# Two attention workers of a Trainium2 kernel put in step: scores issued together, outputs issued together, a period of 20 batches

## Chip, core and metric

One NeuronCore of a Trainium2 (trn2) chip runs the whole program. The metric is device time in microseconds (us), the median of the runs shown; lower is better.

## What is computed

The reference runs two transformer-like blocks over 256 tokens of width 2048, in float32. The change touches one part of the first block, the sliding-window attention with 16 query heads, 4 key/value heads, head width 64, blocks of 128 tokens and a sink logit per head:

```python
h = rms_norm(x, g_mix_pre)
proj = h @ w_in                       # q, k, v, and the columns of the other branches
aq, ak = rotary(aq), rotary(ak)
scores = where(valid, (aq @ ak^T) * 64**-0.5, -inf)     # a window of 128 keys
probs = softmax(concat([scores, sink]))[..., :-1]
y_attn = probs @ av
```

`y_attn` goes on, through `w_attn_branch`, to a product that is gated and summed with a second branch (a gated recurrence), and then through an output projection, a gated feed-forward and a second block.

## The kernel before, in words

**The stream.** Nearly all the work of the kernel is one long stream of weight tiles, cut into 1804 batches of four 128x128 tiles. The program numbers them as ticks. `Plan` (L222) lays out the order: in the first block the batches 0 to 15, 16 to 31 and 32 to 47 are three "quarters" `qkv` (keys and values, then two quarters of queries), 48 to 79 the groups `hf` 0 to 3 and `hq` 0 to 3 (four batches each), 80 to 95 the quarter `hi` 0, 96 to 127 `hf` and `hq` 4 to 7, 128 to 143 `hi` 1. Every float32 weight is split in two parts: ScalarE copies a batch of it, rounded, to `hi` (`half`, L1074, traced as L1079), VectorE takes the rest, `lo = raw - hi` (`low_half`, L1643, traced as L1633). TensorE multiplies both parts: the `hi` matmuls with 512 moving columns, then the `lo` ones.

**Ticks and look-ahead.** Each engine walks through the ticks in order. At tick t ScalarE makes `hi` of batch t + 5 and VectorE `lo` of batch t + 5 (`LOOK` is 5); both rings hold six batches (`SPL`), so `hi` of batch b waits until TensorE is through with batch b - 6. TensorE at tick t first issues whatever is due on its agenda and then batch t (L1032 to L1044).

**The agenda.** All other work is written as Python generators that say at which tick they go on (`yield at + n`); `Agenda.run` (L325) issues what is due at a tick in the order in which it was registered. Groups of the stream are registered before attention. On ScalarE and VectorE the agenda comes before the split of batch t + 5 at the ticks in `URGENT` (L1052: the last two of each quarter, and all from 48 on), after it elsewhere. A finished group at tick g.last + 1 has a copy (L1085, ScalarE), a sum and a scaling (VectorE); one tick later `hf` has two sigmoids (ScalarE, L1142 and L1143) and two multiplications (VectorE), `hq` has one of each.

**Attention.** Eight items x = 0 to 7 (two pairs of heads each) are shared by two workers: `attention(0)` has x = 0, 2, 4, 6, `attention(1)` has 1, 3, 5, 7. Each worker has its own two PSUM banks (3 and 4, or 5 and 6), its own score buffer `a_s` and transposed buffer `a_pt`. For one item, with ticks counted from the item's start:

- TensorE (L727), +0: scores, four matmuls of 64 rows, two at a time on the two row halves of the array; each float32 matmul is two instructions.
- VectorE (L2185), +1: scale and mask (L2202), row maxima (L2207, L2208), three small ones with the sink. This is called the max block below.
- ScalarE (L1446), +3: four exponentials with their sums and one for the sink (L1457, L1459).
- VectorE, +6: sum, reciprocal, two multiplications. This is called the probability block.
- TensorE, +10: six transposes (L750).
- ScalarE, +11: two copies to `a_pt` (L1463).
- TensorE, +13: outputs, six matmuls of 64 output rows, two at a time on the two column halves (L758 to L762).
- ScalarE, +14: copy to `HS` (L1468); VectorE, +14: its low part (`lower`, L2229), which frees the bank for the worker's next scores.

In the timeline the scores are traced as `64*128`, the outputs as `128*64` and nearly everything else as `128*128`. Worker 0 starts at tick 38, worker 1 at tick 47, and each has a period of 18 ticks. The query quarter that ends at tick 47 is rotated by VectorE at ticks 46 and 47 (L1694) and transposed by TensorE at ticks 51 and 55 (L672). The recurrence `hgrn` starts at ticks 121 and 193 (`HG`, L594) and uses the same banks.

Of the kernel before, what the change touches and what calls it, by code (L numbers as in the profile page):

```python
# [51 lines left out]
AQ, AK, AV, HQ, HF, HI, HG, GA, GB = 0, 1024, 1280, 1536, 2560, 3584, 4608, 5632, 7680  # L52
# [280 lines left out]
def program(nc, d, out):  # L333

    plan = Plan()
    by = plan.by
    ctx = ExitStack()
    with ctx:
# [251 lines left out]
            return max(after_root(g) + 1, gate.last + after_root(gate) + int(x) - g.last)  # L590


        ATT, ATT_STEP = [by["qkv", 1].last + 7, by["qkv", 1].last + 16], 18
        HG = [ATT[1] + 4 * ATT_STEP + 2, ATT[1] + 4 * ATT_STEP + 74]  # L594

        HG_TURN = by["hg", 1].last + 4
        IDX, IDX_STEP, TOP_STEP = by["iq", 0].last + 12, 2, 2
# [17 lines left out]
        def tensor(eng, counting=False):  # L615
            on, agenda = On(eng, counting), Agenda()
# [110 lines left out]
            def attention(w):  # L727
                b = [2 * w + 3, 2 * w + 4]
                for k, x in enumerate(range(w, 8, 2)):
                    at = k * ATT_STEP  # L730
                    if k:
                        yield at
                    gp, j = x // 4, x % 4
                    on.wait_ge(laid, "over")
                    on.wait_ge(laid, (by["qkv", 1 + gp].g, 1))
                    for i in range(2):
                        clear(b[i])
                    for q0, kn, o in queries:
                        for i, keys in enumerate((a_ka, a_kb)):
                            row = 64 * ((j + i) % 2)  # L740
                            half = slice(row, row + 64)
                            t = mm(bank[b[i]][:, o:o + kn], a_qa[2 * gp + i][j // 2][half, q0:q0 + P],
                                   keys[j // 2][half, 0:kn], True, True)
                            if q0:
                                t.then_inc(a_pe.next((x, "scores", i)), 1)
                    yield at + 10
                    on.wait_ge(a_dve, (x, "probs"))
                    for i in range(2):
                        for m, c in enumerate((0, P, 2 * P)):
                            t = eng.transpose(bank[b[i]][:, m * P:(m + 1) * P], a_s[w][:, i, c:c + P], ident)  # L750
                        t.then_inc(a_pe.next((x, "turned", i)), 1)
                    yield at + 13
                    on.wait_ge(a_act, (x, "laid"))
                    on.wait_ge(t_act, (by["qkv", 0].g, 1))
                    v0, v1 = (a_vt[:, m, 64 * j:64 * j + 64] for m in range(2))
                    o = [bank[b[0]][64 * i:64 * i + 64, 0:T] for i in range(2)]
                    for i in range(2):
                        mm(o[i][:, 0:P], v0, a_pt[w][:, i, 0:P], True, True)  # L758
                    for i in range(2):
                        mm(o[i][:, P:T], v0, a_pt[w][:, i, P:2 * P], True, False)  # L760
                    for i in range(2):
                        t = mm(o[i][:, P:T], v1, a_pt[w][:, i, 2 * P:3 * P], False, True)  # L762
                    t.then_inc(a_pe.next((x, "out")), 1)
                    free[b[0]] = [(ready, ("attention", 2 * j + gp))]
                    free[b[1]] = [(a_act, (x, "laid"))]
# [171 lines left out]
                agenda.at(NORM_AT[name] + (5 if name == "mix" else 2), spread_root(name))  # L937
            agenda.at(TABLE, table())
            for w in range(2):
                agenda.at(ATT[w], attention(w))  # L940
                agenda.at(HG[w], hgrn(w))
                agenda.at(DSA[w], latent(w))
            agenda.at(IDX, index())
# [127 lines left out]
        def scalar(eng, counting=False):  # L1071
            on, agenda = On(eng, counting), Agenda()
# [373 lines left out]
            def attention(w):  # L1446
                sc = small[:, 40 + 16 * w:56 + 16 * w]
                nm, sm, es = (sc[:, 4 * i:4 * i + 4] for i in range(1, 4))
                b = [2 * w + 3, 2 * w + 4]
                for k, x in enumerate(range(w, 8, 2)):  # L1450
                    at = k * ATT_STEP
                    yield at + 3
                    on.wait_ge(a_dve, (x, "max"))
                    for h in range(2):
                        for i in range(2):
                            part = a_s[w][:, h, parts[i]]
                            eng.activation(part, part, ACT.Exp, bias=nm[:, i * 2 + h:i * 2 + h + 1],  # L1457
                                           accum_out=sm[:, i * 2 + h:i * 2 + h + 1])
                    eng.activation(es, es, ACT.Exp).then_inc(a_act.next((x, "exp")), 1)  # L1459
                    yield at + 11  # L1460
                    for i in range(2):
                        on.wait_ge(a_pe, (x, "turned", i))
                        t = eng.copy(a_pt[w][:, i, :], bank[b[i]][:, 0:3 * P])  # L1463
                    t.then_inc(a_act.next((x, "laid")), 1)
                    yield at + 14
                    c = 2 * (x % 4) + x // 4
                    on.wait_ge(a_pe, (x, "out"))
                    eng.copy(HS[:, c, 0:T], bank[b[0]][:, 0:T]).then_inc(upper.next(("attention", c)), 1)  # L1468
# [114 lines left out]
            agenda.at(by["wout", 1].last, p_split(0))  # L1583
            agenda.at(by["down1", (3, 1)].last + 2, p_split(1))
            for w in range(2):
                agenda.at(ATT[w], attention(w))
                agenda.at(HG[w], hgrn(w))
                agenda.at(DSA[w], latent(w))
            agenda.at(IDX, index())
# [39 lines left out]
        def vector(eng, counting=False):  # L1629
            on, agenda = On(eng, counting), Agenda()  # L1630
# [554 lines left out]
            def attention(w):  # L2185
                sc = small[:, 40 + 16 * w:56 + 16 * w]
                st, nm, sm, es = (sc[:, 4 * i:4 * i + 4] for i in range(4))
                b = [2 * w + 3, 2 * w + 4]
                s = a_s[w]

                def by_half(a):
                    return a.rearrange("p (i h) -> p i h", i=2)

                for k, x in enumerate(range(w, 8, 2)):
                    at = k * ATT_STEP
                    yield at + 1
                    gp, j = x // 4, x % 4
                    if k:
                        on.wait_ge(a_pe, (x - 2, "turned", 1))
                    for i in range(2):  # L2200
                        on.wait_ge(a_pe, (x, "scores", i))
                        stt(s[:, i, :], bank[b[i]][:, 0:3 * P], 0.125, const("sw"), ALU.mult, ALU.add).then_inc(  # L2202
                            a_dve.next((x, "scores", i)), 1)
                    on.wait_ge(a_dve, (x, "scores", 1))
                    if k:
                        on.wait_ge(a_act, (x - 2, "exp"))
                    eng.tensor_reduce(st[:, 0:2], s[:, :, parts[0]], AX.X, ALU.max)  # L2207
                    eng.tensor_reduce(st[:, 2:4], s[:, :, parts[1]], AX.X, ALU.max).then_inc(a_dve.next((x, "own")), 1)  # L2208
                    a = PCOL["sinks"][0] + 4 * j + 2 * gp
                    sk = prm[:, a:a + 2].unsqueeze(1).to_broadcast([P, 2, 2])  # L2210
                    on.wait_ge(a_dve, (x, "own"))
                    tt(by_half(st), by_half(st), sk, ALU.max).then_inc(a_dve.next((x, "sink")), 1)
                    on.wait_ge(a_dve, (x, "sink"))
                    ts(nm, st, -1.0, None, ALU.mult).then_inc(a_dve.next((x, "minus")), 1)
                    on.wait_ge(a_dve, (x, "minus"))
                    tt(by_half(es), by_half(nm), sk, ALU.add).then_inc(a_dve.next((x, "max")), 1)
                    yield at + 6
                    on.wait_ge(a_act, (x, "exp"))
                    tt(sm, sm, es, ALU.add).then_inc(a_dve.next((x, "sum")), 1)
                    on.wait_ge(a_dve, (x, "sum"))  # L2220
                    eng.reciprocal(sm, sm).then_inc(a_dve.next((x, "over")), 1)
                    on.wait_ge(a_dve, (x, "over"))
                    for i in range(2):
                        part = s[:, :, parts[i]]
                        t = tt(part, part, sm[:, 2 * i:2 * i + 2].unsqueeze(2).to_broadcast([P, 2, P * (i + 1)]), ALU.mult)
                    t.then_inc(a_dve.next((x, "probs")), 1)
                    yield at + 14
                    c = 2 * j + gp
                    lower(HS[:, c, :], bank[b[0]][:, 0:T], ("attention", c))  # L2229

# [203 lines left out]
            agenda.at(by["wout", 1].last + 1, p_split(0))  # L2434
            agenda.at(by["down1", (3, 1)].last + 2, p_split(1))
            for w in range(2):
                agenda.at(ATT[w], attention(w))
                agenda.at(HG[w], hgrn(w))
                agenda.at(DSA[w], latent(w))
            agenda.at(IDX, index())  # L2440
# [159 lines left out]
        @block.tensor  # L2600
        def _(eng):
            tensor(eng)
# [130 lines left out]
```

## Time and profile before

| | |
|---|---|
| median of 3 runs | 2639.42 us (2638.59 to 2639.8) |
| the profiled execution, its own time | 2639.12 us |
| its span, first to last instruction | 2637.3 us |
| granted TensorE clock, mean | 0.999 of full speed |
| VectorE, ScalarE busy over the span | 68%, 56% |

The span leaves out 1.8 us around the instructions. TensorE's weight loads are listed apart from its matmuls (PEld beside PE). Matmuls overlap in the pipeline, so the duration of a row of them is longer than the time to the next row: what a row costs is read from start to start. On the other engines the next start is the better measure as well, since neighbours overlap a little.

### The profile page before, as it was taken

The numbers are of one execution on the slowest core, as the hardware profiler recorded it, in microseconds if no ns is written. First come the engines' busy times: TensorE is split into PE (matmuls) and PEld (weight loads), VectorE is DVE, ScalarE is ACT, GpSimd is POOL, SyncE is SP. The second block draws the span as 40 slices with busy tenths as digits, with TensorE's granted clock in tenths as the row PEclk, the third lists the DMA queues.
The fourth block names the chain that finished last, engine by engine and source line by source line (L and its number), as shares of the span: only waits on it lengthen the run. The fifth ranks groups of instructions, "written<-read, shape, count | busy, mean of one in ns | idle before, by whom it ended". The sixth has DMA issues, their size and how long they took to land.

```text
span 2637.3 us, 36558 instructions
## 1 busy us (share of the span) xinstructions
PE 2619.0 (99%) x13002; PEld 2195.3 (83%) x13002; DVE 1792.8 (68%) x3281; ACT 1477.4 (56%) x2854; POOL 38.8 (1%) x56
## 2 busy tenths in 40 slices
PE   9999999999999999999999999999999999999998
PEld 7888888888788888888887888888888888888887
DVE  7877566565655555555557678765698768866875
ACT  7775555455644444444447665554666546655654
POOL 0000000000000000000003000000000000000000
PEclk9999999999999999999999999999999999999999
DMA  8455547666655765565555555555556565566554
GB/s 284 147 166 161 183 147 240 193 207 192 193 191 185 211 204 191 190 193 189 190 180 184 171 165 187 173 157 167 180 183 193 191 190 186 191 192 191 186 191 160
DMA packets 136806, 492.95 MB, mean 187 GB/s; under 512 B 15704, under 2 KB 16216, under 8 KB 135856
## 3 DMA queue, kind: packets, MB, share of 16 engines
q1 hardware_dynamic: 134064, 480.04, 57.0%
q0 software_dynamic: 2272, 10.31, 1.2%
q8 instruction: 103, 1.69, 0.3%
q14 instruction: 79, 0.65, 0.1%
q10 hardware_dynamic: 288, 0.26, 0.0%
HBM read 488.44 MB, written 4.21 MB: 187 GB/s over the span
## 4 chain that ended last, share of the span: by engine, by line
PE 96%; DVE 1%; DMA 1%; ACT 1%; issue 0%; SPq 0%; DVEq 0%; ACTq 0%
PE bank L620 95%; DMA raw<-in_ws_mix 1%; PE bank L659 0%; DVE lo L1633 0%; PE bank L714 0%; DVE X L1636 0%; ACT sq_t L1184 0%; PE bank L750 0%; DVE arena L1633 0%; ACT hi L1079 0%; DVE XS L1636 0%; DVE arena L1636 0%; PE bank L911 0%; PE bank L879 0%; PE bank L683 0%
## 5 line engine op out<-in xcount | busy, mean ns | idle before, releaser
L1633 DVE TENSOR_TENSOR lo<-raw,hi 128x512 fp32r<-128x512 f32 x1804 | 1232.8, 691 | 762.7 <-ACT hi L1079 606.4
L1079 ACT CAST hi<-raw 128x512 fp32r<-128x512 f32 x1804 | 1103.8, 619 | 872.3 <-PE bank L620 852.6
L620 PE MATMUL bank<-hi,XS 128*128 128x512 f32 x3008 | 837.5, 392 | 4.6 <-DVE XS L1636 3.1
L620 PEld LDWEIGHTS bank<-hi,XS 128*128 128x128 f32 x3008 | 557.8, 188 | 123.0 <-ACT hi L1079 6.8
L620 PE MATMUL bank<-XS,hi 128*128 128x512 f32 x2224 | 614.1, 397 | 0.2 <-DVE XS L1636 0.2
L620 PE MATMUL bank<-hi,HS 128*128 128x512 f32 x1968 | 551.3, 391 | 0.0
L620 PE MATMUL bank<-lo,XS 128*128 128x512 f32 x1504 | 486.6, 389 | 0.0
L620 PEld LDWEIGHTS bank<-hi,HS 128*128 128x128 f32 x1968 | 366.8, 188 | 75.8 <-ACT hi L1079 1.3
L620 PEld LDWEIGHTS bank<-XS,hi 128*128 128x128 f32 x2224 | 380.4, 189 | 57.6 <-issue 2.9
L620 PEld LDWEIGHTS bank<-XS,lo 128*128 128x128 f32 x2224 | 341.1, 189 | 47.3
L620 PE MATMUL bank<-XS,lo 128*128 128x256 f32 x2224 | 354.0, 281 | 0.0
L620 PEld LDWEIGHTS bank<-lo,XS 128*128 128x128 f32 x1504 | 282.3, 188 | 59.5
L620 PE MATMUL bank<-lo,HS 128*128 128x512 f32 x984 | 324.7, 389 | 0.0
L620 PEld LDWEIGHTS bank<-lo,HS 128*128 128x128 f32 x984 | 184.7, 188 | 39.2 <-DVE lo L1633 0.4
L1085 ACT COPY tmp_t<-bank 128x256 f32<-128x256 f32 x147 | 54.0, 373 | 82.5 <-PE bank L620 82.4
L1636 DVE SCALAR_TENSOR_TENSOR u_t<-u_t,prm 128x255 f32<-128x255 f32 (+1 forms) x176 | 84.9, 483 | 8.9
L1301 ACT ACTIVATE u_t<-u_t,prm 128x256 f32<-128x256 f32 x88 | 53.0, 602 | 44.9 <-DVE u_t L1633 44.9
L620 PE MATMUL bank<-arena 128*128 128x128 f32 (+4 forms) x560 | 70.4, 297 | 0.0
L620 PEld LDWEIGHTS bank<-arena 128*128 128x128 f32 (+2 forms) x560 | 57.5, 180 | 8.3 <-issue 2.4
L1633 DVE TENSOR_TENSOR u_t<-bank,tmp_t 128x256 f32<-128x256 f32 x112 | 47.3, 422 | 16.6 <-ACT tmp_t L1085 16.6
L1633 DVE TENSOR_TENSOR arena<-arena 128x256 f32<-128x256 f32 (+7 forms) x110 | 51.2, 507 | 0.6
L1633 DVE TENSOR_TENSOR u_t<-u_t,r_t 128x256 f32<-128x256 f32 x104 | 44.2, 425 | 3.6
(202 smaller groups left out, 996.0 us busy)
## 6 DMA issues: line engine op xcount, KB each, us to landing
raw<-in_ws_ffn SPq DMA_DIRECT2D x528, 512.0 KB, 3.5
raw<-in_ws_mix SPq DMA_DIRECT2D x338, 512.0 KB, 3.5
raw<-in_ws_ple SPq DMA_DIRECT2D x35, 512.0 KB, 4.2
arena<-in_gains POOLq DMA_DIRECT2D x4, 1024.0 KB, 6.5
X<-in_xt POOLq DMA_DIRECT2D x1, 2048.0 KB, 12.4
t5rows<-t5row POOLq DMA_DIRECT2D x8, 256.0 KB, 4.5
out<-arena SPq DMA_DIRECT2D x8, 256.0 KB, 2.6
X<-in_x SPq DMA_DIRECT2D x7, 256.0 KB, 4.7
```

Source lines behind the costliest of these rows:

```text
L620: return eng.matmul(o, l, r, start=start, stop=stop, skip_group_check=True)
L1079: eng.copy(hi[:, b % SPL, :], raw[:, u % RAW, part * BW:(part + 1) * BW]).then_inc(halved.next(b), 1)
L1085: eng.copy(low(g), bank[g.bank][:, T:2 * T]).then_inc(copied.next(g.g), 1)
L1301: eng.activation(v, tile(g.u[0]), ACT.Identity, scale=col("cw", 176 + j), bias=col("cb", j)).then_inc(curved.next((g.g, "v")), 1)
L1633: return eng.tensor_tensor(o, a, b, op)
L1636: return eng.scalar_tensor_tensor(out=o, in0=a, scalar=s, in1=b, op0=op0, op1=op1)
```

## The change

Both workers start at the same tick, and the period is 20 ticks. Worker 1's max block, exponentials, probability block, transposes and the copies to `a_pt` come four ticks after worker 0's (`ATT_LAG`). The outputs of both move to +17, their copies and low parts to +18. The start of `hgrn` is written in other terms; by the batch numbers it is at ticks 121 and 193 as before. With the start at tick 38, items 0 and 1 have their scores at 38, items 2 and 3 at 58, then 78 and 98; transposes are at 48 and 52, outputs at 55, copies at 56, and so on every 20 ticks. No instruction is added or removed.

```diff
-        ATT, ATT_STEP = [by["qkv", 1].last + 7, by["qkv", 1].last + 16], 18
-        HG = [ATT[1] + 4 * ATT_STEP + 2, ATT[1] + 4 * ATT_STEP + 74]
+        ATT, ATT_STEP, ATT_LAG = by["qkv", 1].last + 7, 20, (0, 4)
+        HG = [ATT + 4 * ATT_STEP + 3, ATT + 4 * ATT_STEP + 75]
...
-                    yield at + 10
+                    yield at + 10 + ATT_LAG[w]
                     on.wait_ge(a_dve, (x, "probs"))
...
-                    yield at + 13
+                    yield at + 17
                     on.wait_ge(a_act, (x, "laid"))
...
-                    yield at + 3
+                    yield at + 3 + ATT_LAG[w]
                     on.wait_ge(a_dve, (x, "max"))
...
-                    yield at + 11
+                    yield at + 11 + ATT_LAG[w]
...
-                    yield at + 14
+                    yield at + 18
                     c = 2 * (x % 4) + x // 4
                     on.wait_ge(a_pe, (x, "out"))
...
-                    yield at + 1
+                    yield at + 1 + ATT_LAG[w]
                     gp, j = x // 4, x % 4
...
-                    yield at + 6
+                    yield at + 6 + ATT_LAG[w]
                     on.wait_ge(a_act, (x, "exp"))
...
-                    yield at + 14
+                    yield at + 18
                     c = 2 * j + gp
```

On all three engines `agenda.at(ATT[w], attention(w))` becomes `agenda.at(ATT, attention(w))`.

## Rows read from the trace of the kernel before

**Rows 1.** The page: busy time, share of the span and instructions of each engine.

```profile
PE 2619.0 (99%) x13002; PEld 2195.3 (83%) x13002; DVE 1792.8 (68%) x3281; ACT 1477.4 (56%) x2854; POOL 38.8 (1%) x56
```

**Rows 2.** The page: the chain that ended last, share of the span by engine.

```profile
PE 96%; DVE 1%; DMA 1%; ACT 1%; issue 0%; SPq 0%; DVEq 0%; ACTq 0%
```

**Rows 3.** Timeline of PE, one scores burst between batches: start us, us, what.

```profile
105.10 0.64 PE L620 MATMUL bank<-XS,lo 128*128 128x256 f32 x4
...
106.50 0.63 PE L620 MATMUL bank<-XS,lo 128*128 128x256 f32 x4
107.07 0.93 PE L620 MATMUL bank<-arena 64*128 64x128 f32 x8
...
108.96 0.63 PE L620 MATMUL bank<-XS,lo 128*128 128x256 f32 x4
```

**Rows 4.** The same burst in shorter windows: matmuls still to come at each start.

```profile
107.28 0.71 PE L620 MATMUL bank<-arena 64*128 64x128 f32 x6
...
107.39 0.60 PE L620 MATMUL bank<-arena 64*128 64x256 f32 x4
...
107.61 0.38 PE L620 MATMUL bank<-arena 64*128 64x256 f32 x2
```

**Rows 5.** Timeline of PE, one burst of outputs between batches.

```profile
113.81 0.64 PE L620 MATMUL bank<-XS,lo 128*128 128x256 f32 x4
114.38 0.88 PE L620 MATMUL bank<-arena 128*64 128x128 f32 x12
...
116.22 0.63 PE L620 MATMUL bank<-XS,lo 128*128 128x256 f32 x4
```

**Rows 6.** Timeline of PE, the six transposes of item 1 between batches.

```profile
93.65 0.64 PE L620 MATMUL bank<-XS,lo 128*128 128x256 f32 x4
94.13 0.82 PE L750 MATMUL bank<-cst,arena 128*128 128x128 f32 x6
94.70 1.17 PE L620 MATMUL bank<-XS,hi 128*128 128x512 f32 x4
```

**Rows 7.** Timeline of VectorE: item 1's probability block, splits, a group's sum, item 2's max block.

```profile
91.50 0.16 DVE L1633 TENSOR_TENSOR small<-small 128x4 f32<-128x4 f32 x1
...
91.91 1.03 DVE L1633 TENSOR_TENSOR arena<-arena,small 128x256 f32<-128x256 f32 x2
92.86 1.89 DVE L1633 TENSOR_TENSOR lo<-raw,hi 128x512 fp32r<-128x512 f32 x3
94.66 0.42 DVE L1633 TENSOR_TENSOR u_t<-bank,tmp_t 128x256 f32<-128x256 f32 x1
...
95.46 0.68 DVE L1633 TENSOR_TENSOR lo<-raw,hi 128x512 fp32r<-128x512 f32 x1
...
96.93 1.01 DVE L1636 SCALAR_TENSOR_TENSOR arena<-bank,cst 128x384 f32<-128x384 f32 x2
...
99.51 1.29 DVE L1633 TENSOR_TENSOR lo<-raw,hi 128x512 fp32r<-128x512 f32 x2
```

**Rows 8.** Timeline of ScalarE: a group's sigmoids, table load, item 2's exponentials, split, a copy.

```profile
95.58 0.42 ACT L1142 ACTIVATE arena<-u_t 128x256 f32<-128x256 f32 x1 [1.87 <-DVE u_t L1633]
...
96.21 0.61 ACT L1079 CAST hi<-raw 128x512 fp32r<-128x512 f32 x1
...
98.11 1.28 ACT L1457 ACT_TABLE_LOAD   x1
99.63 0.40 ACT L1457 ACTIVATE arena<-arena,small 128x128 f32<-128x128 f32 x1 [0.24 <-DVE small L1633]
...
101.50 0.60 ACT L1079 CAST hi<-raw 128x512 fp32r<-128x512 f32 x1
102.01 0.36 ACT L1085 COPY tmp_t<-bank 128x256 f32<-128x256 f32 x1
```

**Rows 9.** Timeline of VectorE: rotation of the first token half of the last query quarter.

```profile
76.06 1.54 DVE L1636 SCALAR_TENSOR_TENSOR arena<-bank,cols,arena 128x512 f32<-128x512 f32 x3 [0.91 <-PE bank L620]
...
78.24 0.69 DVE L1633 TENSOR_TENSOR lo<-raw,hi 128x512 fp32r<-128x512 f32 x1
```

More of the change, by code:

```diff
@@ L939, in tensor @@
             for w in range(2):
-                agenda.at(ATT[w], attention(w))
+                agenda.at(ATT, attention(w))
                 agenda.at(HG[w], hgrn(w))
@@ L1585, in scalar @@
             for w in range(2):
-                agenda.at(ATT[w], attention(w))
+                agenda.at(ATT, attention(w))
                 agenda.at(HG[w], hgrn(w))
@@ L2436, in vector @@
             for w in range(2):
-                agenda.at(ATT[w], attention(w))
+                agenda.at(ATT, attention(w))
                 agenda.at(HG[w], hgrn(w))
```

## The prediction

> **What bounds the kernel now.** I read the busy times first: TensorE (PE) is busy for 2619.0 of 2637.3 us [rows 1], and the chain of waits that ended last is 96% PE [rows 2]. So only two things can move the time: fewer microseconds in PE's own stream, or a wait of PE for something that is late. Everything here lies in the stretch from about 62 to 190 us. There I went through PE's timeline from start to start, and then held VectorE's and ScalarE's timelines against it.
>
> A batch costs PE 1.40 us undisturbed (105.10 to 106.50, the starts of two successive rows of low matmuls) [rows 3]; in the quarters I use 1.37. With one scores burst in between it is 2.46 (106.50 to 108.96), so a burst costs 1.06 [rows 3]. Inside it the pairs start at 107.07, 107.28, 107.39 and 107.61 [rows 3, 4]: a 128-column pair runs at 0.11 and a 256-column pair at 0.22 once it is flowing. The outputs make 2.41 of a batch, so 1.01 [rows 5]. The transposes, which leave the array at 128*128, cost about 0.57 (94.13 to 94.70) [rows 6], no more than six steps of about 0.1: only the changes of shape cost extra.
>
> **What it removes.** A second item's scores behind the first need 0.11 + 0.11 + 0.22 + 0.22 = 0.66 instead of 1.06: 0.40 saved, four times, 1.6 us. A second item's outputs are six pairs of 128 columns, 6 x 0.11 = 0.66 instead of 1.01: 0.35, four times, 1.4 us. Together **-3.0 us**. The bounds: nothing per merged burst if the change of item drains the array as a change of shape does (0), and -3.3 if the first pair's slow 0.21 goes as well. I take 3.0, since the pairs inside a burst already change bank and row half at full pace. The transposes stay 0.57 each. Where the transposes of the last query quarter met the outputs of item 0 (tick 51), they now meet those of items 0 and 1 (tick 55): the same. DMA issues and SP's and POOL's queues are not moved; `hgrn` starts at its old ticks. TensorE's order of groups is unchanged.
>
> **What it adds: VectorE and ScalarE get two items at once.** Prices from start to start: probability block 1.36 until the queue goes on, 1.44 until its end (91.50 to 92.94); one split by VectorE 0.60 (three in 1.80); a group's sum and scaling 0.80 (94.66 to 95.46), 0.92 until the sigmoid starts; max block 2.58 (96.93 to 99.51) [rows 7, 8]. On ScalarE: two sigmoids 0.63, a table load 1.28 (I count 1.30), an item's exponentials 1.87 (99.63 to 101.50), a split 0.51, a copy 0.36 [rows 8]. Today's margin is small: item 1's probabilities end at 92.94 and PE wants them at 94.13, 1.2 us later [rows 6, 7].
>
> Items 2 and 3 (scores at tick 58). Worker 0's max block at tick 59 is early enough: the splits have caught up by then. But ScalarE's tick 61 now holds, in this order, the sigmoids of group `hf` 2, a table load, worker 0's exponentials, and the split of batch 66; before, that load was fetched while ScalarE had time (it began at 98.11, the max block ended at 99.51) [rows 7, 8]. VectorE waits for that split and then has worker 1's max block *ahead* of worker 0's probabilities. Counted from the start of batch 59's low matmuls: they end 0.64; copy 0.36, 1.00; sum and scaling 0.92, 1.92; sigmoids 0.63, 2.55; load 1.30, 3.85; exponentials 1.87, 5.72; split of batch 66 on ScalarE 0.55, 6.3; two splits on VectorE 1.2, 7.5; worker 1's max block 2.58, 10.1; split 0.6, 10.7; sum of `hf` 3 0.8, 11.5; probabilities 1.44, **12.9**. PE is at the transposes (tick 68) after eight batches and 0.48, at **11.7**: it waits **1.2**. Worker 1: from the sum of `hf` 3 at 11.6 sigmoids 0.63, load 1.30, exponentials 1.87, split 0.5 (15.9), three splits on VectorE 1.85, sum 0.8, probabilities 1.44: 20.0. PE, at 13.0 after its wait, needs 0.57, 1.48 and three batches of 1.40: 19.3. It waits **0.8**. The outputs at tick 75 find both copies about 0.2 early.
>
> Items 4 and 5 (tick 78): the same chain, but after it the quarter `hi` has no sum (-0.8), and `hq` one sigmoid (-0.3), while PE's batches are 0.2 shorter in all: **0.4**, and worker 1 in time.
>
> Items 6 and 7 (tick 98): as items 2 and 3, but the last table was the exponentials', so the sigmoids of tick 101 need a load too. ScalarE is free for it at 1.00 + 0.51, so it ends at 2.8 instead of 1.92: 0.9 later. **2.1 + 0.8**.
>
> Items 0 and 1 (tick 38), counted from the scores. VectorE: max block from 4.5 to 7.1; exponentials to 9.0; splits of 47 and 48 to 10.8; worker 1's max block to 13.4; a split; worker 0's probabilities to 15.4. PE's transposes are due after 1.52 + 1.52, six batches of 1.37 and six half batches (ticks 45 to 47, one token half each): 15.4, so about 0.1. Then VectorE has a split (16.0), the rotation of the last query quarter, 2.18 per half [rows 9], a split between: 21.0. Today it stands ready and waits 0.91 for PE there [rows 9]; now it comes late. PE wants to transpose the rotated queries at 20.3: 0.7. Worker 1's probabilities follow, 0.1. Together **0.9**.
>
> The waits add up to 0.9 + 2.0 + 0.4 + 2.9 = **6.2 us**. Behind a waiting transpose stands the whole stream, so each costs its length; the splits, gated by PE, slip along with it. Their bounds: below, 1.7, if each of the eight blocks comes 0.8 sooner than I count; above, 10, if each is 0.5 later. The profiled execution: 2639.1 - 3.0 + 6.2 = 2642.3; the median stands 0.3 above it, so **2642.6 us**, +0.12%. A measurement of this kernel can tell about 0.2% (5.3 us) from no change, so this counts as none.
>
> One rule would make it worse. On the rows a table load takes 1.28 and ends at 99.39; the exponentials start at 99.63, after 0.24 that the trace puts to VectorE, not to the load [rows 8]. The Trainium skill (ScalarE: Activation LUTs, What ACT_TABLE_LOAD costs) adds a drain of about 1380 ns to the 1283 ns, 2.66 us a switch. By that page the six exposed loads on these chains would make the sum some 8 us more, 2651. The trace agrees with its 1283 and shows no such drain behind the load, so I keep the row; 0.01 of the longer chains' chance is for it.
>
> **Rivals.**
> *The waits do not come* (the blocks find gaps, PE's queue hides them): then 3.0 is left, 2636.4. For it: VectorE is busy for 68% and ScalarE for 56% [rows 1], and each late block is late by little over 1 us. Against it: in-order queues, and a margin of 1.2 us today. With half the waits it is 2639.5.
> *The banks are late* (slower by over 0.2%). The next scores need both items' low parts (L2229), which now come in the same tick, two ticks ahead of the scores instead of four, behind two copies on ScalarE. By the same counting they are ready some 0.8 us before PE asks. If ScalarE's copies come over 0.8 late, PE waits at the scores of ticks 58, 78 and 98; if it is by 1.3 each time, that is 3.9 more: 2646.5, and a wait there pushes nothing else forward.
> *It does not pack*: if PE drains between the two items of a burst, the 3.0 goes: 2645.6. Against it the even starts [rows 4].
>
> **How the numbers follow.** The forecast (waits of 3.5 to 8 us) has 0.56, waits that nearly vanish 0.22, late banks or longer chains 0.17, no packing 0.05. The forecast and the vanishing waits lie within 0.2%, as does no packing in part with fewer waits; over 5.3 us slower needs waits of over 8.3: 0.20 with the upper end of the forecast. Over 5.3 us faster has no source, since the bursts give 3.3 at most: 0.02 for what I don't see. The range reaches from the full gain, 2636.3, to the late banks, 2647.
>
> **What would show it.** Right: scores rows of x16 and output rows of x24, four each, with 1.7 of extra time; PE idle ahead of L750 with VectorE as its releaser, at ticks 68, 72, 88, 108 and 112, and ahead of L683 at tick 51. Wrong: no idle time on PE between 62 and 190 us (then the first rival), idle time ahead of the 64*128 scores (the second), or a merged burst that costs 2 us (the third).

## The result, and the profile after

The changed kernel takes 2645.78 us (median of 18 runs, 2643.81 to 2647.24); the kernel before, in the same comparison, 2639.43 (18 runs). The ratio is 1.0022, 95% interval 1.0015 to 1.0028: slower by 6.35 us, 0.24%. The prediction said 2642.6, range 2636.3 to 2647.

The page's busy times and the chain's shares by engine, which answer to [rows 1, 2]:

```profile
PE 2620.2 (99%) x13002; PEld 2198.1 (83%) x13002; DVE 1792.4 (68%) x3281; ACT 1477.2 (56%) x2854; POOL 38.7 (1%) x56
...
PE 95%; DVE 3%; ACT 1%; issue 1%; DMA 1%; SPq 0%; DVEq 0%; ACTq 0%
```

The span went from 2637.3 to 2644.0, PE's busy time by only 1.2: the rest is PE waiting, and two points of the chain passed to VectorE.

**What was saved.** PE's timeline around the outputs of items 2 and 3 and the scores of items 4 and 5, which answers to [rows 3, 5]:

```profile
125.27 0.63 PE L620 MATMUL bank<-XS,lo 128*128 128x256 f32 x4
125.83 1.53 PE L620 MATMUL bank<-arena 128*64 128x128 f32 x24
...
128.32 0.64 PE L620 MATMUL bank<-XS,lo 128*128 128x256 f32 x4
...
131.12 0.63 PE L620 MATMUL bank<-XS,lo 128*128 128x256 f32 x4
131.69 1.58 PE L620 MATMUL bank<-arena 64*128 64x128 f32 x16
...
134.24 0.63 PE L620 MATMUL bank<-XS,lo 128*128 128x256 f32 x4
```

A batch with two outputs takes 3.05 from start to start, 1.65 over the plain 1.40, where two bursts took 2 x 1.01: 0.37 saved. One with two scores takes 3.12, 1.72 over, where two took 2 x 1.06: 0.40 saved. Four of each give 3.1 us.

**What was lost.** All rows of PE's timeline between 62 and 200 us that have idle time ahead of them (in brackets: us, and what ended it). The kernel before has none there. The ends of matmuls are modelled, so a bracket understates a delay: the transposes with 1.39 start 1.54 after they are due by the starts of the rows, and a delay of 0.3 at tick 52 shows no bracket at all.

```profile
77.58 0.87 PE L750 MATMUL bank<-cst,arena 128*128 128x128 f32 x6 [0.20 <-DVE arena L1633]
83.14 0.44 PE L683 MATMUL bank<-cst,arena 128*128 128x128 f32 x2 [0.27 <-DVE arena L1633]
113.56 0.87 PE L750 MATMUL bank<-cst,arena 128*128 128x128 f32 x6 [1.39 <-DVE arena L1633]
120.83 0.87 PE L750 MATMUL bank<-cst,arena 128*128 128x128 f32 x6 [0.79 <-DVE arena L1633]
147.79 0.88 PE L750 MATMUL bank<-cst,arena 128*128 128x128 f32 x6 [0.63 <-DVE arena L1633]
182.79 1.54 PE L750 MATMUL bank<-cst,arena 128*128 128x128 f32 x6 [2.26 <-DVE arena L1633]
```

These are ticks 48, 51, 68, 72, 88 and 108. The last row is also slow: 1.54 where the others have 0.87. What follows it:

```profile
179.89 0.63 PE L620 MATMUL bank<-XS,lo 128*128 128x256 f32 x4
...
183.99 2.06 PE L620 MATMUL bank<-XS,hi 128*128 128x512 f32 x4
...
186.50 1.09 PE L620 MATMUL bank<-XS,hi 128*128 128x512 f32 x4
...
190.71 0.82 PE L750 MATMUL bank<-cst,arena 128*128 128x128 f32 x6
...
192.77 0.40 PE L620 MATMUL bank<-XS,hi 128*128 128x512 f32 x1
```

Transposes and the batch behind them take 3.71 us here (182.79 to 186.50) and 2.06 undisturbed (190.71 to 192.77). The table by stretches has the reason in the third column from the right, the granted clock (columns: stretch, length, busy us and instructions of PE, PEld, VectorE, ScalarE and POOL, granted clock, DMA share, GB/s):

```profile
176.00:180.00 4.00, 4.00 (x24) 3.48 (x24) 3.75 (x10) 3.19 (x6) 0.00 (x0) 1.00 0.36 123
183.00:186.00 3.00, 3.00 (x11) 2.62 (x11) 0.97 (x4) 2.99 (x12) 0.00 (x0) 0.50 0.54 168
...
1507.50:1510.50 3.00, 2.99 (x10) 2.48 (x10) 2.69 (x8) 1.70 (x4) 0.00 (x0) 0.50 0.00 0
```

Behind the longest wait TensorE was granted 0.50, that is 1.2 instead of 2.4 GHz. It happened once more at 1507 us, far behind the change, after idle times of 1.79 and 0.35 that the kernel before has too (1.80 and 0.35), without losing the clock there.

**Where the 6.7 us of the two profiles lie.** As a ruler for the stage I use the row of low matmuls ahead of the first scores and the first `bank<-hi,XS` row behind the recurrence's first sums, which are the same two batches in each kernel. After:

```profile
61.43 0.61 PE L620 MATMUL bank<-lo,XS 128*128 128x512 f32 x2
...
217.21 1.09 PE L620 MATMUL bank<-hi,XS 128*128 128x512 f32 x4
```

and before:

```profile
61.69 0.61 PE L620 MATMUL bank<-lo,XS 128*128 128x512 f32 x2
...
211.74 1.09 PE L620 MATMUL bank<-hi,XS 128*128 128x512 f32 x4
```

155.78 against 150.05: the stage lost **5.73**. Ahead of it the changed kernel was 0.26 early; at 1507 us the half clock cost some 1.3 (2.96 from 1507.67 to 1510.63, where before the same work took 1.68). Together 6.8, which is the 6.7 of the spans but for 0.1.

### The profile page after: what moved, and what is told of

Read it like the earlier page. It is cut to its first block, busy times and chain, and to the rows that moved or that the text cites. A ratio compares the mean times of both kernels' runs of the same rounds, so it can differ in the third digit from the quotient of the medians.

```text
span 2644.0 us, 36555 instructions
## 1 busy us (share of the span) xinstructions
PE 2620.2 (99%) x13002; PEld 2198.1 (83%) x13002; DVE 1792.4 (68%) x3281; ACT 1477.2 (56%) x2854; POOL 38.7 (1%) x56
## 4 chain that ended last, share of the span: by engine, by line
PE 95%; DVE 3%; ACT 1%; issue 1%; DMA 1%; SPq 0%; DVEq 0%; ACTq 0%
PE bank L620 94%; DVE lo L1633 1%; DMA raw<-in_ws_mix 1%; PE bank L659 0%; DVE arena L1633 0%; DVE arena L1636 0%; PE bank L714 0%; DVE X L1636 0%; ACT hi L1079 0%; PE bank L750 0%; ACT arena L1457 0%; ACT L1457 0%; DVE u_t L1633 0%; DVE XS L1636 0%; DVE small L2208 0%
```

## Experiments

All diffs are against the changed kernel; e6 to e9 are told by what they add to e3 or e5. My theory: PE loses what VectorE and ScalarE can't deliver in time, because two items now go through their in-order queues together. It has three parts to tell apart: the deadline (the tick of the transposes), the order within the queues, and the table loads. The "stage" below is measured with the ruler above, as a difference to the 150.05 of before; the changed kernel has +5.73. The runs of the kernel before beside e1 to e4 have a median of 2639.72, beside e5 to e7 2639.88, beside e8 to e10 2640.44.

**e1: later deadlines.** A period of 24 ticks, three ticks more to the transposes and outputs.

```diff
-ATT, ATT_STEP, ATT_LAG = by["qkv", 1].last + 7, 20, (0, 4)
+ATT, ATT_STEP, ATT_LAG = by["qkv", 1].last + 7, 24, (0, 4)
-yield at + 10 + ATT_LAG[w]
+yield at + 13 + ATT_LAG[w]
```

and so on for the copies (+14), outputs (+20) and what follows them (+21); the recurrence starts 16 ticks later.

> The changed kernel with a period of 24 ticks instead of 20: transposes at +13 and +17, copies to a_pt at +14 and +18, outputs at +20, copies at +21 (the recurrence starts 16 ticks later). Scores and outputs stay merged, and so does the order of the work on VectorE and ScalarE; each chain only gets three ticks (4.2 us) more before TensorE asks. Theory (the merged bursts give 3.1 us and all the loss is waiting at the transposes, 2.8 us at most each): no wait ahead of the transposes of ticks 62 and later, no stretch at half clock there, of the waits only some 0.5 at the rotated queries (tick 51) left, so 2636.5 to 2637, about 2.5 below the kernel before. Rival (merging itself gives nothing, or two items at once overload VectorE and ScalarE whatever the deadlines): waits of 2 us or more in this stage, 2639.5 or more.

Measured 2645.09, ratio 1.0017 (1.0007 to 1.0026): a miss, it gained next to nothing, and the second half of the rival (too much for the two engines whatever the deadlines) came true. No transposes of the scores wait any more, but PE waits elsewhere:

```profile
82.89 0.44 PE L683 MATMUL bank<-cst,arena 128*128 128x128 f32 x2 [1.34 <-DVE arena L1633]
...
122.11 1.19 PE L620 MATMUL bank<-XS,hi 128*128 128x512 f32 x4 [1.43 <-ACT hi L1079]
...
201.19 1.20 PE L620 MATMUL bank<-XS,hi 128*128 128x512 f32 x4 [2.77 <-ACT hi L1079]
203.00 1.48 PE L750 MATMUL bank<-cst,arena 128*128 128x128 f32 x6
```

The second and third are the stream itself: a batch stands there without its `hi`. ScalarE shows why:

```profile
114.37 1.28 ACT L1151 ACT_TABLE_LOAD   x1
117.86 0.42 ACT L1151 ACTIVATE u_t<-u_t 128x256 f32<-128x256 f32 x1 [2.21 <-DVE u_t L1633]
118.30 1.28 ACT L1457 ACT_TABLE_LOAD   x1
...
121.46 1.64 ACT L1079 CAST hi<-raw 128x512 fp32r<-128x512 f32 x3
```

Worker 1's exponentials, and what they wait for (VectorE's sum behind its max block, a table load), stand in ScalarE's queue ahead of the next splits. So the deadline was only where the lateness came out. Without it the same chain eats the look-ahead of five batches.

**e2: fill the longest wait.** Eight matmuls of 512 columns into a bank of worker 0 ahead of item 6's transposes, whose results nobody reads.

```diff
                     yield at + 10 + ATT_LAG[w]
+                    if x == 6:
+                        on.wait_ge(a_dve, (x, "scores", 1))
+                        idle(bank[b[0]], 8)
```

> The changed kernel with eight matmuls of 512 columns (1.8 us) put ahead of the transposes of item 6, where TensorE idles for 2.26 us; their result is overwritten. Theory (the idle time there is followed by a stretch at half the granted clock, which costs 1.6 us on top of the wait): the idle shrinks to about 0.4, the clock stays at full in that stretch, the transposes start at the same time, and the time is about 1.6 below the changed kernel's, 2644.1. Rival (the half clock fell there by chance in one execution, or has nothing to do with the idle): no difference, 2645.8. If the extra matmuls only push the stream: up to 1.8 slower.

Measured 2644.65, ratio 1.0019 (1.0009 to 1.0028); stage +5.11. The clock stayed at 1.00, and only 0.6 came back: once items 6 and 7 ran at full pace, worker 1's wait appeared that the slow stretch had hidden.

```profile
183.00:186.00 3.00, 3.00 (x20) 2.66 (x20) 0.96 (x4) 2.99 (x12) 0.00 (x0) 1.00 0.54 158
...
182.81 0.88 PE L753 MATMUL bank<-cst,arena 128*128 128x128 f32 x6 [0.42 <-DVE arena L1636]
...
190.08 0.87 PE L753 MATMUL bank<-cst,arena 128*128 128x128 f32 x6 [0.79 <-DVE arena L1636]
```

That is one execution of each kernel, and the intervals of the times overlap. The mean granted clock of every run says more: 0.998 in 11 of the 18 runs of the changed kernel (its profile, with two stretches at half clock, has 0.998 too), in none of the 10 of e2, and in 4 of the 85 of the kernel before beside the experiments. So the loss of clock goes with the long wait. A mean of 0.999 does not rule out a single stretch (the profiles of e3, e4 and e10 have one each), so how often the wait costs the clock these runs leave open.

**e3: VectorE's order.** Worker 1's max block behind worker 0's probabilities instead of ahead of them; worker 1's transposes a tick later.

```diff
-yield at + 1 + ATT_LAG[w]
+yield at + (1, 6)[w]
-yield at + 10 + ATT_LAG[w]
+yield at + (10, 15)[w]
-yield at + 11 + ATT_LAG[w]
+yield at + (11, 14)[w]
```

> The changed kernel with another order on VectorE: worker 1's max block at +6 behind worker 0's probability block (it was at +5, ahead of it), its transposes at +15 and its copies to a_pt at +14. Period, merged bursts and table loads stay. Theory (worker 0's transposes wait because a max block of 2.6 us stands ahead of its probabilities): worker 0's waits of 1.4, 0.6 and 2.3 at ticks 68, 88 and 108 go, and with the last the half clock; worker 1's grow no more than 0.3 to 1.0 at ticks 73 and 113; tick 51 stays. Sum of waits about 2.3 instead of 8.8: 2638.7. Rival (two items at once are simply too much for the two engines, so the wait moves to worker 1 in full): 2644 to 2646.

Measured 2640.6, ratio 1.0002 (0.9993 to 1.0012); stage +0.02. All five waits at the transposes of the scores are gone, so the rival falls, but the time is 1.9 above the forecast: two waits that I had not foreseen came up ahead of batches, for ScalarE's `hi`.

```profile
115.99 1.19 PE L620 MATMUL bank<-XS,hi 128*128 128x512 f32 x4 [0.42 <-ACT hi L1079]
...
182.39 1.19 PE L620 MATMUL bank<-XS,hi 128*128 128x512 f32 x4 [1.15 <-ACT hi L1079]
```

The third that is left is 0.67 ahead of the rotated queries. From start to start the three cost 2.9, nearly all that the merging saves. The order, with worker 1's later tick, is worth 5.7 us of the stage.

**e6: and a split between.** e3, and worker 1's exponentials at +8 instead of +7.

> The reordered kernel (worker 1's max block behind worker 0's probabilities) with worker 1's exponentials one tick later on ScalarE, +8 instead of +7, so that the split of one more batch goes ahead of them. Theory (what is left there, 0.42 and 1.15 us of idle time ahead of a batch with ScalarE's split as its releaser, is that split behind the exponentials): both go to 0.2 or less, 1.5 to 2 below the reordered kernel: 2638.8. Rival (ScalarE is behind with all its splits): the waits move one batch on, 2640.6.

Measured 2638.62, ratio 0.9998 (0.9989 to 1.0007); stage -1.44. Both waits for `hi` are gone (0.67 and a new 0.41 at a transpose stay).

**e4: no table loads.** The sigmoids of `hf` and `hq` become exponentials, so that ScalarE keeps one table; the gates of the second branch are thus other values.

```diff
-eng.activation(A["b"][:, w], u, ACT.Sigmoid)
+eng.activation(A["b"][:, w], u, ACT.Exp, scale=-0.001)
```

and the same for the other two sigmoids.

> The changed kernel with the sigmoids of the groups hf and hq computed as exponentials of a small multiple of their input, so that ScalarE never has to change its table between them and the attention's exponentials; the values are not the reference's, the instructions and sizes are. Theory (each late block of items 2 to 7 has one exposed table load of 1.28 in its chain, worker 0 of items 6 and 7 two): the waits at ticks 68, 72, 88 and 108 shrink by 1.3 or more each, to 0.2 at most, and the half clock goes; the waits of items 0 and 1 (1.2 in all) have no load in them and stay. 2638.5. Rival (the loads lie beside other waits and the order on VectorE alone sets the lateness): no change, 2645.8.

Measured 2638.69, ratio 0.9996 (0.9987 to 1.0006); stage -1.41. Of the waits only 0.20 and 0.27 are left (ticks 48 and 51). So removing the loads cures it as well as the order with the split between (e6): loads and order lie on one chain, and taking either out of it removes the waits at ticks 68, 72, 88 and 108. ScalarE's timeline, e4 and behind it the changed kernel:

```profile
101.75 0.40 ACT L1143 ACTIVATE arena<-u_t 128x256 f32<-128x256 f32 x1
102.05 0.39 ACT L1457 ACTIVATE arena<-arena,small 128x128 f32<-128x128 f32 x1
```

```profile
102.66 0.40 ACT L1143 ACTIVATE arena<-u_t 128x256 f32<-128x256 f32 x1
103.08 1.28 ACT L1457 ACT_TABLE_LOAD   x1
104.38 0.41 ACT L1457 ACTIVATE arena<-arena,small 128x128 f32<-128x128 f32 x1
```

The switch costs 1.72 - 0.30 = 1.42 us from start to start.

**e5: both workers' blocks early.** Max blocks at +1 and +3, exponentials at +3 and +4 (+7 for item 1), probabilities at +4 and +8 (+10 for item 1); PE's ticks as in the changed kernel.

```diff
-yield at + 1 + ATT_LAG[w]
+yield at + (1, 3)[w]
-yield at + 6 + ATT_LAG[w]
+yield at + (4, 8 if k else 10)[w]
-yield at + 3 + ATT_LAG[w]
+yield at + (3, 4 if k else 7)[w]
```

> The changed kernel with worker 1's max block at +3 on VectorE (where VectorE idles for 3 us until a split of ScalarE's), its exponentials at +4 right behind worker 0's (so one table load serves both; for items 0 and 1 they stay at +7), and the probability blocks at +4 and +8 (+10 for item 1). TensorE's ticks, the merged bursts and the period of 20 stay. Theory (the loss is in the order of the blocks on the two in-order engines and in the table loads between them): no wait of TensorE over 0.3 in this stage, the full 3.1 is left, 2636.6, about 3 below the kernel before. Rival (the order is not what matters; two items at once leave ScalarE's splits late wherever the exponentials stand): waits of 1 us and more ahead of batches of the stream, 2639.5 or more.

Measured 2637.23, ratio 0.9991 (0.9982 to 1.0); stage -2.48. Worker 1's max block now runs while VectorE waits for ScalarE's exponentials, no longer ahead of worker 0's probabilities, and its exponentials follow worker 0's under the same table (but for item 1's): ScalarE has 7 table loads between 60 and 200 us, 11 in the changed kernel and in the one before. One wait with a bracket is left:

```profile
187.97 0.88 PE L620 MATMUL bank<-arena 128*64 128x128 f32 x12
189.16 0.88 PE L620 MATMUL bank<-arena 128*64 128x128 f32 x12 [0.32 <-ACT arena L1463]
```

There the second item's outputs come 1.19 behind the first's, so that burst gains nothing from the merge: of eight, seven are left.

**e7, e8, e9, e10: is it the merging that saves?** e7 took e5 and brought worker 0's outputs forward to +13, its copies to +14.

> The kernel with the early blocks, but worker 0's outputs at +13 and their copies at +14, so only the scores are merged. Theory (a merged pair of output bursts saves 0.37): four output bursts more between batches, 1.5 us slower than with the outputs merged, 2638.1, and still 1.6 below the kernel before. Rival (the saving of a merged burst is given back elsewhere): the same as with merged outputs, 2636.6.

Measured 2642.75, ratio 1.0013 (1.0004 to 1.0022): a miss by 4.6, and no answer. The early outputs waited for ScalarE's copies (1.44 and 2.62 us ahead of two `x12` rows). So e8 and e9 part the two items by one tick only, beside an unchanged e5 (e10).

```diff
-yield at + 17
+yield at + (16, 17)[w]
```

> The kernel of e5_blocks_early (no wait of note left, 2637.2), with one thing undone: worker 0's outputs at +16, worker 1's at +17, so that a batch stands between them; the copies to HS and the low parts stay at +18. Both workers' a_pt are there by then. If the merge saves what the rows say, TensorE's timeline has eight rows of x12 with about 1.0 us of extra time each in place of four of x24 with 1.65, and the time is 4 x 0.36 = 1.4 us above e5's: 2638.7. If the saving is only in how the rows are read (no packing of two items), the time stays at e5's 2637.2. Rival: the chain of waits sets the time anyway and the saving is eaten: no change.

```diff
-                    if k:
-                        yield at
+                    if k or w:
+                        yield at + w
```

> The kernel of e5_blocks_early with worker 1's scores one tick behind worker 0's (+1 instead of +0); VectorE reads them at +3 as before. If the merge of the scores saves what the rows say, there are eight rows of x8 with 1.06 us of extra time each in place of four of x16 with 1.72, and the time is 4 x 0.40 = 1.6 us above e5's: 2638.8. If it does not save, it stays at 2637.2.

> The kernel of e5_blocks_early unchanged, on the same chip as the two runs beside it, as what they are compared with: 2637.2, ratio 0.999 to the kernel before.

Measured: e8 2638.88, ratio 0.9995 (0.9986 to 1.0003); e9 2639.9, 0.9997 (0.9988 to 1.0006); e10 2638.03, 0.9991 (0.9982 to 1.0). By medians the parting costs 0.9 and 1.9 us; the intervals overlap, so the stage decides. The ruler's two rows in e10, e8 and e9:

```profile
60.29 0.61 PE L620 MATMUL bank<-lo,XS 128*128 128x512 f32 x2
...
207.85 1.09 PE L620 MATMUL bank<-hi,XS 128*128 128x512 f32 x4
```

```profile
62.23 0.62 PE L620 MATMUL bank<-lo,XS 128*128 128x512 f32 x2
...
210.73 1.09 PE L620 MATMUL bank<-hi,XS 128*128 128x512 f32 x4
```

```profile
61.70 0.61 PE L620 MATMUL bank<-lo,XS 128*128 128x512 f32 x2
...
210.94 1.09 PE L620 MATMUL bank<-hi,XS 128*128 128x512 f32 x4
```

147.56 (e5 has 147.57, so in the one kernel that was profiled twice the ruler repeats to 0.01), 148.50 and 149.24. Parting the outputs costs 0.94, which is three bursts (the fourth gained nothing) at 0.31, where the rows had said 0.37; parting the scores costs 1.68, four at 0.42, where they had said 0.40. Together that is 2.62, about as much as e5's stage is shorter than that of before (2.48). By that sum the gain is the merging's, and the early blocks only keep the waits from eating it; a kernel with both parted was not run.

So e5 is the version to keep. Its stage is 2.5 us shorter than that of before and 8.2 shorter than that of the change. By medians e5 is 2.65 and (as e10) 2.41 us under the kernel before on two chips; each interval reaches up to 1.0, so against the kernel before the runs alone leave a small doubt.

## Why the prediction was right, and where it was not

**The saving** was right: 3.0 forecast, 3.1 measured, and no drain between the items of a burst. The rival "it doesn't pack" falls with e8 and e9. The Trainium skill (TensorEngine Tiling (Array Packing), Key Properties) says that a change of tiling mode drains TensorE, a change of tile within a mode does not; the trace agrees, with 0.3 to 0.4 us for a burst's two changes of shape.

**The mechanism of the loss** was right. Each link of the chain that I counted for items 2 and 3 can be checked against VectorE's timeline. Counted from the start of batch 59's low matmuls at 100.34:

```profile
106.88 1.29 DVE L1633 TENSOR_TENSOR lo<-raw,hi 128x512 fp32r<-128x512 f32 x2 [3.10 <-ACT hi L1079]
108.09 1.02 DVE L1636 SCALAR_TENSOR_TENSOR arena<-bank,cst 128x384 f32<-128x384 f32 x2
...
110.67 0.69 DVE L1633 TENSOR_TENSOR lo<-raw,hi 128x512 fp32r<-128x512 f32 x1
111.28 0.42 DVE L1633 TENSOR_TENSOR u_t<-bank,tmp_t 128x256 f32<-128x256 f32 x1
...
112.08 0.16 DVE L1633 TENSOR_TENSOR small<-small 128x4 f32<-128x4 f32 x1
```

The splits start at 6.5 (I had 6.3), the max block at 7.8 (7.5), the next split at 10.3 (10.1), the sum at 10.9 (10.7), the probabilities at 11.7 (11.5), and PE's transposes at 13.2 (12.9). Nothing is out of order. Of the 0.3 that it is late, 0.08 comes ahead of the sigmoids, 0.11 between them and the table load, and 0.09 at ScalarE's split of batch 66 (0.64 until VectorE goes on, where I counted 0.55); the load, the exponentials and VectorE's blocks took what I had counted to within 0.04.

**The size** was off by 3.2 us of 6.35. The term that was mis-sized is "the waits add up to 6.2". Measured from start to start:

| items | forecast | measured |
|---|---|---|
| 0 and 1 | 0.9 | 1.2: 0.4 at tick 48, about 0.45 at 51, 0.3 at 52 |
| 2 and 3 | 1.2 + 0.8 | 1.6 + 1.0 |
| 4 and 5 | 0.4 | 0.85 |
| 6 and 7 | 2.1 + 0.8 | 2.4 + 1.65 behind it, worker 1 in time |
| sum | 6.2 | 8.7 |

8.7 - 3.1 = 5.6, against the ruler's 5.73. Two things make the difference of 2.5. One is that in every row of the table the waits came out longer, by 0.2 to 0.45 each (among items 0 and 1 the one at tick 51 came out shorter than the 0.7 that I had). A small part of that is 0.06 per wait that I left out: transposes behind a wait take 0.63 to the next row (113.56 to 114.19) where they take 0.57 undisturbed [rows 6]. The other is the step "so each costs its length", which failed for the longest wait: behind it the clock was at half, for another 1.65. That same slow stretch gave worker 1 the time it lacked, so its 0.8 did not come; e2 took the one away and got the other.

The rest, 0.6 of the median's 6.35, lies outside the stage. In the profiles it is the half clock at 1507 us less an earlier start. Whether the changed kernel meets that stretch more often than the kernel before does is open: it appears in the profiles of e1, e3, e4 and e10 as well, in that of e7 in part, and not in those of e2, e5 (the same kernel as e10), e6, e8 and e9.

**A reading that was too narrow.** I treated the transposes' ticks as the constraint. e1 moved them and the time stayed: the chain through ScalarE delays the stream's own splits by as much. In e1 the wait ahead of L683 even grew, to 1.34.

**The table load.** The row decided rightly: e4 prices a switch at 1.42, and the first exponential starts 1.30 behind the start of the load (103.08 to 104.38). The Trainium skill (ScalarE: Activation LUTs, What ACT_TABLE_LOAD costs) adds a drain to the load and has 2.66 us a switch, by which the sum would have been some 2651, an estimate; no row here shows that drain. The loads are still a large part of the chain, as e4 shows.

**The rivals.** "The waits do not come" was wrong. "The banks are late" has the nearest number (2646.5) by accident: no `x16` row has idle time ahead of it. The range held the time, though near its upper end. The result, 0.24%, is just beyond the 0.2% that I called no change, in the class that had 0.20; its interval (0.15 to 0.28%) spans the bound.

## What to carry to other kernels

Merging small matmuls of a different shape into one burst pays for the shape changes saved, here 0.3 to 0.4 us each, but it also sends two items at once through the engines that feed them: count each in-order queue's whole chain, table loads included, before moving anything. If such a chain is late, moving the consumer's deadline only moves the wait (e1); reorder the queue so that one item's results leave before the other's work begins, or both items share one table load (e3, e5). And a stage is best measured between the same two batches in both traces: that repeated to 0.01 us in two profiles of one kernel here, where ratios from eleven runs left a doubt of some 2 us.

## What I had not expected of the hardware

Half clock after short idle times, and not by their length alone. PE was granted 0.50 behind idle times of 2.26 us (the changed kernel) and at least in part behind 2.77 (e1, 0.66 on average from 201 to 206 us, transposes 1.48 instead of 0.82), but full clock behind 2.62 (e7's profile; 4 of e7's 10 runs have the lower mean clock of 0.998) and behind 1.39 and 0.79. At the same place near 1500 us, after the same 1.79 and 0.35, one profile of a kernel kept the clock and another lost it:

```profile
1500.56 1.16 PE L620 MATMUL bank<-XS,hi 128*128 128x512 f32 x4 [0.17 <-DVE XS L1636]
```

```profile
1498.30 2.05 PE L620 MATMUL bank<-XS,hi 128*128 128x512 f32 x4
```

(e5 and e10, the same matmuls). What decides it these runs don't show. It is worth 1.1 to 1.7 us each time, as much as one of the waits themselves.
